# Activations of a split-precision block: high and low halves stored as interleaved pairs

### What does this kernel compute?

```python
def ffn_sublayer(x, shift, scale, gate, norm_w, wi, wo):
    return x + 0.5 * gate * swiglu(modulate(rms_norm(x, norm_w), shift, scale), wi, wo)

def swiglu(h, wi, wo):                      # wi: 2048 x 11264, wo: 5632 x 2048
    g, u = jnp.split(h @ wi, 2, axis=-1)
    return (jax.nn.silu(g) * u) @ wo

# reference(), for the context tokens; the latent tokens go the same way
xc = ffn_sublayer(xc, sh1, sc1, g1, norm_ffn1_w[l], ffn1_wi[l], ffn1_wo[l])
mq, mk, mv, mo, mg, aq, ak, av, gm, ga = mixer_inputs(xc, sh2, sc2, norm_mix_w[l], w_in[l])
...
xc = xc + g2 * merge_branches(hm, ha, gm, ga, w_proj_m[l], w_proj_a[l], w_out[l])
xc = ffn_sublayer(xc, sh3, sc3, g3, norm_ffn2_w[l], ffn2_wi[l], ffn2_wo[l])
```

### What does the change do?

The high and the low tile of each activation become one tile with a last axis of two, high at index 0 and low at index 1. The names `xT_hi`, `xT_lo`, `hT_hi`, `hT_lo`, `hcT_hi` and `hcT_lo` become views of it with a step of two values (8 bytes) along the tokens. No other line is edited: the loads, the rounding copies and the subtractions read and write through these views. The bytes taken in all are the same.

```diff
--- before.py
+++ after.py
@@ -135,8 +135,8 @@
             return t
 
         x = place("x", [P, GROUPS, D])
-        xT_hi = place("xT_hi", [P, KD, TOK], F32R)
-        xT_lo = place("xT_lo", [P, KD, TOK], F32R)
+        xT = place("xT", [P, KD, TOK, 2], F32R)
+        xT_hi, xT_lo = xT[:, :, :, 0], xT[:, :, :, 1]
         raw_w = place("raw_w", [P, RAW, 4, CH])
         w_hi = place("w_hi", [P, SPL, 2, CH], F32R)
         w_lo = place("w_lo", [P, SPL, 2, CH], F32R)
@@ -157,8 +157,8 @@
         AFTER_ACC = top[0]
         h = place("h", [P, GROUPS, CH])
         sg = place("sg", [P, GROUPS, CH])
-        hT_hi = place("hT_hi", [P, 4, TOK], F32R)
-        hT_lo = place("hT_lo", [P, 4, TOK], F32R)
+        hT = place("hT", [P, 4, TOK, 2], F32R)
+        hT_hi, hT_lo = hT[:, :, :, 0], hT[:, :, :, 1]
         xm = place("xm", [P, KD, TOK], at=AFTER_ACC)
         Z = place("Z", [P, GROUPS, ZW], at=SLOT)
         SCR = top[0]
@@ -226,8 +226,8 @@
         probT = place("probT", [P, 2, CH])
         assert top[0] <= END
 
-        hcT_hi = place("hcT_hi", [P, KD, TOK], F32R, at=SCR)
-        hcT_lo = place("hcT_lo", [P, KD, TOK], F32R)
+        hcT = place("hcT", [P, KD, TOK, 2], F32R, at=SCR)
+        hcT_hi, hcT_lo = hcT[:, :, :, 0], hcT[:, :, :, 1]
         sgm = place("sgm", [P, GROUPS, CH], at=SLOT)
         sga = place("sga", [P, GROUPS, CH])
         mix = place("mix", [P, GROUPS, D], at=SLOT + 16384)
```

### Where does the old version spend its time?

One profiled execution on the slowest core, in us unless ns is written; L12 is line 12 of the kernel. 1 busy time (PEld: TensorE's weight loads), 2 busy tenths in 40 slices (PEclk: granted clock), 3 DMA queues, 4 the chain that ended last, 5 costly groups with the idle time before them and its releaser, 6 DMA issues.

```text
span 2427.3 us, 29221 instructions
## 1 busy us (share of the span) xinstructions
PE 2315.6 (95%) x11108; PEld 1798.5 (74%) x11108; DVE 1249.6 (51%) x1289; ACT 931.9 (38%) x1083; POOL 59.9 (2%) x57
## 2 busy tenths in 40 slices
PE   5699999999999998999977999998999999999998
PEld 0277777777777776777766888787888888888886
DVE  1154455554555547444457455455455555555557
ACT  0253333333333334433445344345434444444442
POOL 0000000000000000000040000000000000000000
PEclk7699999999999998999989999999999999999999
DMA  9969788787787875789611555655555555555553
GB/s 367 330 215 323 253 285 284 253 310 264 280 289 251 304 272 191 277 297 321 231 50 42 185 193 181 202 196 175 186 196 190 190 194 190 189 190 189 191 190 112
DMA packets 273183, 547.86 MB, mean 226 GB/s; under 512 B 9022, under 2 KB 9190, under 8 KB 272880
## 3 DMA queue, kind: packets, MB, share of 16 engines
q1 hardware_dynamic: 193936, 386.36, 46.8%
q10 hardware_dynamic: 76176, 151.15, 17.2%
q0 software_dynamic: 3024, 9.71, 1.4%
HBM read 543.73 MB, written 3.46 MB: 225 GB/s over the span
## 4 chain that ended last, share of the span: by engine, by line
PE 91%; DMA 4%; DVE 3%; ACT 1%; issue 0%; ACTq 0%; DVEq 0%
PE ps L525 27%; PE ps L527 27%; PE ps L526 27%; PE ps L486 5%; DMA ada_w_sb<-in_ada_w 4%; PE ps L512 1%; PE ps L600 1%; DVE w_lo L1145 0%; PE ps L496 0%; ACTq L896 0%; PE ps L749 0%; DVE x L1276 0%; DVE acc L1274 0%; PE ps L834 0%; PE ps L730 0%
## 5 line engine op out<-in xcount | busy, mean ns | idle before, releaser
L1145 DVE TENSOR_TENSOR w_lo<-raw_w,w_hi 128x1024 fp32r<-128x1024 f32 x728 | 895.6, 1231 | 898.6 <-ACT w_hi L885 898.1
L885 ACT CAST w_hi<-raw_w 128x1024 fp32r<-128x1024 f32 x728 | 765.5, 1053 | 1246.1 <-PE ps L527 1210.5
L525 PE MATMUL ps<-w_hi,xT_hi 128*128 128x512 f32 x2080 | 823.1, 396 | 5.1 <-DVE xT_lo L1201 2.6
L527 PE MATMUL ps<-w_hi,xT_lo 128*128 128x512 f32 x2080 | 811.2, 390 | 0.0
L526 PE MATMUL ps<-w_lo,xT_hi 128*128 128x512 f32 x2080 | 811.0, 390 | 0.0
L525 PEld LDWEIGHTS ps<-w_hi,xT_hi 128*128 128x128 f32 x2080 | 391.3, 188 | 115.7 <-issue 29.3
L527 PEld LDWEIGHTS ps<-w_hi,xT_lo 128*128 128x128 f32 x2080 | 391.1, 188 | 83.0
L526 PEld LDWEIGHTS ps<-w_lo,xT_hi 128*128 128x128 f32 x2080 | 391.6, 188 | 77.5
L525 PE MATMUL ps<-w_hi,hT_hi 128*128 128x512 f32 x704 | 276.4, 393 | 5.6 <-DVE hT_lo L1215 5.6
L527 PE MATMUL ps<-w_hi,hT_lo 128*128 128x512 f32 x704 | 275.4, 391 | 0.0
L526 PE MATMUL ps<-w_lo,hT_hi 128*128 128x512 f32 x704 | 275.1, 391 | 0.0
(11 more groups left out here) (225 smaller groups left out, 867.1 us busy)
## 6 DMA issues: line engine op xcount, KB each, us to landing
raw_w<-in_ffn_wi SPq DMA_DIRECT2D x176, 1024.0 KB, 5.1
ada_w_sb<-in_ada_w ACTq DMA_DIRECT2D x144, 1024.0 KB, 9.5
raw_w<-in_ffn_wo SPq DMA_DIRECT2D x88, 1024.0 KB, 5.0
raw_w<-in_w_in SPq DMA_DIRECT2D x68, 1024.0 KB, 5.3
raw_w<-in_w_out SPq DMA_DIRECT2D x16, 1024.0 KB, 5.1
raw_w<-in_w_proj_m SPq DMA_DIRECT2D x8, 1024.0 KB, 5.0
raw_w<-in_w_proj_a SPq DMA_DIRECT2D x8, 1024.0 KB, 5.1
gate_bc<-gate_dram POOLq DMA_DIRECT2D x6, 1024.0 KB, 9.6
```

The source lines that it names most:

```text
L525: pe.matmul(out, a_hi, w_hi[:, slot, kk, :], start=(first and kk == 0), stop=False)
L527: mm = pe.matmul(out, a_lo, w_hi[:, slot, kk, :], start=False, stop=(last and kk == 1))
L885: act.copy(w_hi[:, us % SPL, :, :], raw_w[:, slot, 2 * half:2 * half + 2, :]).then_inc(hi_ready, 1)
L1145: dve.tensor_tensor(w_lo[:, us % SPL, :, :], raw_w[:, slot, 2 * half:2 * half + 2, :], w_hi[:, us % SPL, :, :].bitcast(F32), ALU.subtract) ...
```

### How fast was the old version?

| what | before |
|---|---|
| time, median of the timed runs | 2425.95 us (2425.51 to 2426.39) |
| span of the profiled execution | 2427.3 us |
| TensorE matmul busy (PE) | 2315.6 us, 95% of the span |
| TensorE weight loads busy (PEld, beside PE) | 1798.5 us, 74% |
| VectorE busy (DVE) | 1249.6 us, 51% |
| ScalarE busy (ACT) | 931.9 us, 38% |
| chain that ended last, by engine | PE 91%, DMA 4%, DVE 3%, ACT 1% |
| chain, lines 525, 526, 527 (the unit's three matmuls) | 27% each |
| units of weights (VectorE's low parts, line 1145) | 728 |

### What happened to the run time?

The kernel now needs 2.3% more time.

The changed kernel takes 2480.91 us (2479.93 to 2481.9) against 2425.95 us: a ratio of 1.0226, with an interval of 1.0197 to 1.0256. It is slower by 55 us, in the upper part of the stated range and above the 2428 us of the likeliest case.

What follows compares the result with a forecast made beforehand. TensorE was taken to bound the kernel where the change acts. The sum was 2426 us before, plus 0 for the loads, plus about 2 for the writers: 2428 us, range 2418 to 2500.

Steps and rivals of the forecast that it cites:

- the likeliest case: Whole kernel: forecast time of 2428 us; staying within 2% was given a chance of 0.72.
- TensorE bounds the kernel and nothing is added to the instructions: Where the change acts: matmuls dominate the chain of waits; count and shape of loads, matmuls, copies and subtractions stay.
- The load gets no longer: Stationary loads: spanning 1024 bytes asks 5.4 bytes per ns, below the moving operand's about 9; adds 0 us.
- A load ends 0.03 to 0.04 us before it is needed: Steady-state matmuls: each 0.19 us load rides behind a matmul, 0.23 us apart; 8736 loads are hidden so.
- The strongest way to the other side: Stationary loads: a second step per value makes 296 ns, adding 603 us, about 3030 us; slower by over 2%: 0.26.
- The writers step too: ScalarE's 24 rounding copies and other writers: doubled copies add 15 us of ScalarE time, few exposed; 0 to 10 us.

### Why was the prediction right in its range and wrong in its likeliest case?

The forecast was 2428 us, in a range of 2418 to 2500 us; the kernel took 2480.91 us, 55 us more than before. The main cause of the 55 us: with the pairs, each of the 8352 matmuls whose stationary operand is xT or hT starts 6.6 ns later after the one before it (226.8 and 226.7 ns before, 233.4 and 233.3 ns after); 8352 x 6.6 ns = 55 us. The extra time does not come from any wait, nor from a load that outlasts the matmul beside it. It comes from the layout of the stationary blocks; that the load of the next block and the weights that stream past meanwhile get in each other's way is what the runs suggest, not what they show. With the high and low blocks in the same bytes but each read without a step, the kernel took 2426.94 us, a ratio of 0.9998 to the kernel before. With no step at all, but with xT and hT starting 96 bytes before and 32 bytes past the weights' place within 256 bytes, it took 2477.46 us, with the same 233.3 ns. So the step is what costs here, and it costs what a lost alignment costs. That the range up to 2500 us held the result is luck: no term or rival of the prediction gives anything between 10 and 603 us, and 55 us were in none of them.

- *TensorE bounds the kernel and nothing is added to the instructions.* Right. The counts are the same, TensorE waited 5.2 and 5.6 us ahead of the 2080 and 704 matmuls of line 525 (xT and hT) where it had waited 5.1 and 5.6, and the chain of waits still lies 91% on it.
- *The load gets no longer, since 1024 bytes in its 0.19 us ask for less than the 9 bytes per ns at which the moving operand is read; so 0 us.* This is the step that failed: the term was mis-sized, 0 us where the measured distances give 55. The recorded load did grow little, from 188 to 193 ns. But the sum compared the rate of one read with that of the other as though each ran alone. They run together: loads start within 0.01 us of matmuls. With the weights moved by 128 bytes and the stationary tile xT left as it was, without a step, the distance for xT went from 226.8 to 232.4 ns, while hT, which had moved along with the weights, stayed at 226.8 ns. The Trainium skill, in "TensorE: Matmul & The Clock Gate", section "Step-by-step: what each phase is for", says that two independent read ports serve the moving operand and the loads. By that alone the place of one against the other would not matter, and this pair of numbers speaks against it.
- *A load ends 0.03 to 0.04 us before it is needed, so a little more would be hidden.* The conclusion did not hold, and the reading was wrong in both directions. With 256 instead of 512 columns the matmuls started 120 ns apart although loads were recorded at 192 ns, so a load record is much longer than the time for which it holds up the next load. And with the tiles displaced and no step the loads stayed at 188 ns while the distance rose to 233.3. The end of a load record is not a deadline that can be set against the next start.
- *The strongest way to the other side: a load of 296 ns would exceed the distance by 69 ns each and make 3030 us.* The mechanism was not the one at work; the load was 193 ns. A layout with a step of four values made such a load, 310 ns, and the distance went to 235 ns only; that kernel took 2535.1 us.
- *The writers step too and cost 0 to 10 us.* Right. The rounding copy went from 618 to 671 ns, 24 x 53 ns = 1.3 us of ScalarE time, and TensorE's waits for these tiles did not grow.
- *What the sum left out:* the 32 gate products read xT as the moving operand. With the step they took 232 ns each in place of 116 ns, 3.6 us in all.

The Trainium skill, in "Advanced Engine Details and Errata", section "SBUF Cachelines", gives lines of 16 bytes and says that at least two hits on a line are needed to absorb the access latency; a step of two float32 values makes two. For the load record that nearly agrees (188, 193 and, with one value in each line, 310 ns). For the moving operand it does not, as the time of the gate products doubled with two values in a line, from 116 to 232 ns, and with one value in a line (the layout with a step of four) it was again 232 ns. And it says nothing of the 6.6 ns.

Two things bear on the size. The profiled spans differ by 52.7 us: the distances of the xT and hT matmuls grew by 53.9 us in all, close to 8352 x 6.6 ns, the gate products added 3.7 us, and the other stretches gave 4.9 us back. And the tile hcT, which lies 32 bytes past the place of the weights, had 233.3 ns before the change and 232.4 ns after it: it had already lost what the others lost.

Settled are the cause in the layout and its size. Left open is what the two reads share, if it is they that clash. With pairs the cost was nothing at 256 and 384 columns, 3.3 ns at 448 and 480, and 6.3 to 6.6 ns at 496 and 512, though a load every 120 ns can get through; that shape fits no simple count of lost turns. Whether some start would free a stepped block of the cost was not tried beyond starts of 0 and 4 bytes (xT and hT) and of 32 and 36 bytes (hcT) past the weights' place, which all had it.

### What carries over to other kernels?

Where matmuls follow each other without a gap, read a cost from the distance of their starts over some dozens of them: 6.6 ns in 227 was 2.3% of this kernel and could be seen neither in a wait nor in the load record. Where matmuls run over nearly 512 float32r columns, as here, store stationary blocks without a step and let them start at the same place within 256 bytes as the weights that stream past; a tile placed 32 bytes off paid as much as the step did. With 256 or 384 columns neither cost anything here. Before a layout is interleaved, look for every reader of the tile: a step of two doubled the time of the few products that stream it.

### What did the runs show of the hardware that was not expected?

- The start of a stationary block against that of the weight tiles counts, with a period of 256 bytes: 226.7 ns per matmul of 512 columns at offset 0, and where blocks at 0, 128, 256 and 384 bytes alternate, 228 ns at 0 and 256 and 233 ns at 128 and 384; about 233 ns at 32, 64 and 96, and 232.4 ns at -128. Moving the weight tiles and all behind them by 128 bytes took the kernel from 2426.61 to 2459.15 us (one run each).
- That cost and the cost of a step of two do not add: hcT, displaced by 32 bytes, had 233.3 ns without the step and 232.4 ns with it. With a step of four it had 237.7 ns, where xT and hT, not displaced, had 235.
- Neither cost a matmul of 256 or 384 columns anything that shows: 118 to 120 ns and 173.4 to 173.6 ns for all tiles, stepped, displaced or neither.
- A load with a step of four values is recorded at 310 ns, 122 more than without a step, and yet costs a matmul of 512 columns only 8 ns.
